# From the up part on, SP issues a pair of weight pieces only once the pair two places ahead has landed

**Profile.** How to read it: one execution, slowest core, us unless ns; L and a number is a source line. 1 busy time by engine, 2 the same in 40 slices (tenths; PEclk the granted TensorE clock), 3 DMA queues, 4 the chain that set the end, 5 groups by cost and what they waited for, 6 DMA issues and landing times.

```text
span 309.1 us, 3452 instructions; the slowest of 8 cores (302.4 to 309.1 us)
## 1 busy us (share of the span) xinstructions
PE 285.5 (92%) x1255; PEld 182.8 (59%) x1255; DVE 172.0 (56%) x278; ACT 156.4 (51%) x246; POOL 1.5 (0%) x7
## 2 busy tenths in 40 slices
PE   2789998699999999999999999988989999999973
PEld 2578867568778888888888844875333333333210
DVE  0599999867899999997899413273111000000001
ACT  2599963945788888889987232573110000000000
POOL 0000000000000000001000000000000000000000
PEclk9979999956999999999999999998788888888867
DMA  7999999958989999999999999999999999999961
GB/s 179 341 350 332 345 312 342 339 210 228 312 277 297 292 329 344 345 344 345 347 331 330 338 351 320 349 340 342 346 347 346 336 347 335 342 312 334 287 235 34
DMA packets 16080, 96.66 MB, mean 313 GB/s; under 512 B 1920, under 2 KB 2432, under 8 KB 5824
## 3 DMA queue, kind: packets, MB, share of 16 engines
q1 hardware_dynamic: 16064, 96.45, 93.6%
HBM read 96.18 MB, written 0.26 MB: 312 GB/s over the span
## 4 chain that ended last, share of the span: by engine, by line
PE 71%; DVE 16%; DMA 9%; issue 1%; ACT 1%; SPq 0%; DVEq 0%
PE bank L1272 22%; PE bank L1236 12%; PE bank L1238 11%; PE bank L1237 11%; DMA w_raw_late<-in_W 7%; DVE w_lo L521 6%; PE bank L1535 3%; DMA w_raw<-in_W 2%; PE bank L1509 2%; PE bank L1467 1%; PE bank L1410 1%; DVE hid_lo L885 1%; PE bank L1400 1%; PE bank L1655 1%; PE bank L1399 1%
## 5 line engine op out<-in xcount | busy, mean ns | idle before, releaser
L521 DVE TENSOR_TENSOR w_lo<-w_raw,w_hi 128x1024 fp32r<-128x1024 f32 (+1 forms) x92 | 105.8, 1194 | 4.6 <-ACT w_hi L623 4.3
L623 ACT ACTIVATE w_hi<-w_raw 128x1024 fp32r<-128x1024 f32 (+1 forms) x92 | 92.6, 1039 | 10.4 <-PE bank L1238 8.7
L1236 PE MATMUL bank<-w_hi,xg_hi 128*128 128x512 f32 (+1 forms) x96 | 38.9, 405 | 1.5 <-DVE w_lo L521 1.2
L1236 PE MATMUL bank<-w_hi,hid_hi 128*128 128x512 f32 x96 | 39.2, 408 | 0.0
L1238 PE MATMUL bank<-w_lo,hid_hi 128*128 128x512 f32 x96 | 38.4, 400 | 0.0
L1237 PE MATMUL bank<-w_hi,hid_lo 128*128 128x512 f32 x96 | 38.4, 400 | 0.0
L1237 PE MATMUL bank<-w_hi,xg_lo 128*128 128x512 f32 (+1 forms) x96 | 37.7, 392 | 0.0
L1238 PE MATMUL bank<-w_lo,xg_hi 128*128 128x512 f32 (+1 forms) x96 | 37.6, 391 | 0.0
L1272 PE MATMUL bank<-w_raw,xg 128*64 128x512 f32 x104 | 26.9, 670 | 0.0
L1236 PEld LDWEIGHTS bank<-w_hi,xg_hi 128*128 128x128 f32 x96 | 18.8, 195 | 6.4 <-DVE w_lo L521 2.8
L1201 DVE SCALAR_TENSOR_TENSOR x<-bank,small,x 128x256 f32<-128x256 f32 x2 | 0.9, 480 | 37.5 <-PE bank L1272 37.5
(11 more groups left out here) (214 smaller groups left out, 295.9 us busy)
## 6 DMA issues: line engine op xcount, KB each, us to landing
w_raw<-in_W SPq DMA_DIRECT2D x65, 1024.0 KB, 14.8
w_raw_late<-in_W SPq DMA_DIRECT2D x14, 1024.0 KB, 22.6
w_raw<-in_W SPq DMA_DIRECT2D x8, 512.0 KB, 28.8
w_raw_late<-in_W SPq DMA_DIRECT2D x6, 512.0 KB, 20.8
w_raw<-in_W SPq DMA_DIRECT2D x2, 768.0 KB, 14.3
w_raw<-in_W SPq DMA_DIRECT2D x4, 256.0 KB, 6.9
memT<-in_memT_d SPq DMA_DIRECT2D x1, 1024.0 KB, 15.6
w_raw<-in_rows_d SPq DMA_DIRECT2D x1, 768.0 KB, 26.9
```

The source lines that it names most:

```text
L521: eng.tensor_tensor(part(w_lo, h % SPLIT, name), part(w_raw, raw_slot(h), name), part(w_hi, h % SPLIT, name).bitcast(F32), ALU.subtract).t ...
L623: act.activation(part(w_hi, h % SPLIT, name), part(w_raw, raw_slot(h), name), ACT.Copy).then_inc(w_hi_done, 1)
L1236: pe.matmul(o, hi, wh, start=start, stop=False)
```

**Old kernel.**

| | before |
|---|---|
| median of 3 runs | 312.78 us |
| the profiled execution's own time | 311.24 us |
| span of its slowest core (core 1) | 309.1 us |
| spans of the 8 cores | 302.4 to 309.1 us |
| mean granted clock, cores 0 to 3 / 4 to 7 (medians) | 0.927 / 0.975 |
| TensorE busy | 285.5 us (92%) |
| VectorE / ScalarE busy | 172.0 / 156.4 us |
| read from HBM | 96.18 MB, 312 GB/s over the span |

**Reference program.**

```python
for i in range(DEPTH):                                   # DEPTH = 2
    h = rms_norm(x, ln_mix[i])
    if i % 2 == 0:
        proj = h @ a_w_in[j]                             # gMLP spatial gating
        ...
    else:
        proj = h @ b_w_in[j]                             # sliding-window attention with sinks
        ...
    cross = memory_cross_attention(xq, mem, ln_mem[i], w_mem_kv[i], xq_norm[i], xk_norm[i])
    x = x + jnp.concatenate([tok, cross], axis=-1) @ w_out
    h = rms_norm(x, ln_mlp[i])
    x = x + jnp.square(jax.nn.relu(h @ w_up[i])) @ w_down[i]
```

**Change tried.**

`UP0_0.0` is piece 28, so `EVEN_FROM` is pair 14. From pair 15 to pair 83 SP now waits, behind the wait for the free place, until pair i-2 has landed in all 16 parts, and issues pair i then. The 12 pieces at the end each wait until the piece four places ahead has landed. Order, sizes, places and all other engines stay as they are.

```diff
+EVEN = 2
+EVEN_FROM = PIECES["UP0_0.0"][0] // LOAD
...
                     sp.wait_ge(turn_done, TURN["DN0_1"] + 1)
+                if i > EVEN_FROM:
+
+                    wait_loaded(sp, LOAD * (i - EVEN))
                 buf, s = raw_place(pair * LOAD)
                 sp.dma_start(buf[:, s:s + LOAD, 0:n], W[i, :, :, 0:n]).then_inc(w_loaded[pair], 16)
...
                 wait_free(raw_pair(h // LOAD)[1] * LOAD + h % LOAD)
+                wait_loaded(sp, h - LOAD * EVEN)
                 load_single(h, w_single[FIRST + i])
```

**Predicted.** It took the DMA stream and TensorE as almost equally long, side by side. A gain of 0 to 2 us at the end and perhaps 1 us of small gaps gave 312.5 us, within 308.5 to 319.

**After the run.** The kernel now needs 9.0% more time.

| | before | after |
|---|---|---|
| median | 315.32 us (6 runs) | 340.69 us (6 runs, 337.79 to 342.18) |
| ratio to before, 95% interval | | 1.090 (1.083 to 1.096) |
| the profiled execution's own time | 311.24 us | 341.48 us |
| span of its slowest core | 309.1 us (core 1) | 339.4 us (core 3) |
| spans of the 8 cores | 302.4 to 309.1 us | 326.2 to 339.4 us |

The account below looks back on a forecast made before the run.

Parts of the forecast that it names:

- The stream and TensorE are almost equally long: Where the change acts, TensorE is busy without a gap (120-140, 240-250 us) and the DMA engines run at 337-344 GB/s.
- a fixed part of 1.9 us: Per load: estimated from the small table load, which landed in 2.4 us, 0.5 us of it transfer at full rate.
- The margin of 1.1 us: At each pair's issue: about 3.05 us of the previous pair's data still queued covers 1.9 us fixed time, sparing about 1.1.
- The slowest of the 16 queues never runs dry: During the limited pair loads: the slowest queue keeps data and sets each landing; the others may idle at no cost.
- Even queues can give back up to 2 us at the end: From 270 us on: TensorE waits only 2.0 us for loads on the slowest core, the ceiling of the gain there.
- The strongest way to slower: Each of 69 pairs loses 0.15 us or more, about 10 us, giving 323 us; slower by over 2% had chance 0.21.
- its two conditions: For the loss in each pair: fixed time above 3.05 us under eight cores' load, or queue lags changing between pairs.

**Why the prediction was wrong.**

It said 312.5 us, within 308.5 to 319, most likely no change. Measured were 340.69 us, 9.0% more. The main cause is that two pairs in flight do not keep the stream of weight loads (the DMA stream) full: each pair of 1.05 MB then takes 3.6 us instead of 3.1 to 3.2 us, and the stream was full from 100 us to almost the end and set the end, so the loss adds up to 28 us. This is shown: with the limit raised from two pairs to three, and every wait for all 16 parts kept, the kernel took 312.24 us, ratio 1.002 (0.999 to 1.005).

Point by point:

- *The stream and TensorE are almost equally long, and the stream is full all the while.* Right. The DMA share was 1.00 at 334 GB/s from 100 to 180 us. So bytes not carried there are never made up. With the limit on layer 0's pairs alone the kernel took 4.6% longer, although TensorE was busy without a gap until 160 us; with it on layer 1's alone, 4.2%.
- *While pair i is issued, the pair ahead still has 3.05 us of data in the queue, which covers a fixed part of 1.9 us with 1.1 us to spare.* **This is the step that failed.** The fixed part was taken from a load of 163.5 KB at the start of the kernel, with little else in the queues. That size was not far off: with one pair in flight a pair landed after 4.9 us, of which 2.95 us are its packets on one engine, so 1.95 us are fixed (2.4 us if every packet had taken the 309 ns that most took). What failed is the cover. At the moment of an issue not 1.05 MB of the pair ahead were left but 0.84 MB, in one case in ten 0.52 MB or less, and they are spread unevenly over the 16 engines: the first part of a pair landed 1.7 us before the last, in the median. An estimate from these figures: the quickest engine has 2.5 - 1.7 = 0.8 us of the pair ahead left when the issue is released, and even with nothing in its way the first packet of a new pair started only 0.93 us after the issue, and the 16th at 1.7 us. In the trace 15.3 of the 16 engines were busy at the issue and 13.1 at 1.5 us after it; with three pairs in flight they stayed at 15.8 or more. The margin of 1.1 us was worked out from means, and an issue waits for the slowest part. Together a landing takes 7.1 to 7.2 us where the full stream needs at most 2 x 3.05 = 6.1 us: the first part comes 5.3 us after the issue instead of 4.4 with one pair in flight, and the last part 1.7 us after the first instead of 0.5. By the Trainium skill, "DMA: Bandwidth & Descriptors", the section on the anatomy of one DMA, a fixed part of about 2 us lies mostly in the confirmation that the last byte has landed; that figure is for loads issued by GpSimd. For the loads of this case, issued by SP, the size of 1.95 us agrees and the place does not: 0.93 us lay ahead of the first packet and 0.34 us behind the last.
- *The slowest of the 16 queues never runs dry, so the others may idle at no cost.* The second half is wrong. The DMA engines were idle for a share of 0.09 of the stretch from 100 to 300 us; of 3.6 us per pair that is 0.3 us, more than half of the loss. The rest is that the engines carried less while busy (about 287 / 0.91 = 315 GB/s, before 333 / 0.99 = 336): a packet of 8 KB took 413 ns in the mean of that stretch, before 386 ns. Whether the slowest queue itself ran dry stays open, since the records do not tell which engine carried a packet. The landings also came less evenly: half of the gaps between two pairs lay outside 2.6 to 4.4 us, where before half lay outside 2.9 to 3.5 us.
- *Even queues can give back up to 2 us at the end.* The queues did become more even: the parts of a pair landed within 1.3 to 1.7 us (medians of the eight cores) instead of 1.7 to 5.0. But with three pairs in flight, where they land within 2.1 us on the slowest core and the stream is full, the time stayed at 1.002 of before. Evenness was worth nothing that was measured.
- *The strongest way to slower: each of 69 pairs loses 0.15 us, about 10 us in all, 323 us.* This named a loss in every pair, and its size was three times too small. Of its two conditions the first, a fixed part above 3.05 us, was not met (1.95 to 2.4 us); the unequal lags of the queues were. From pair 30 to the last piece the stream took 211.5 us instead of 183.6 us, which is 0.47 us for each of the 59 MB in it. Pairs 15 to 30 lost little (pair 30 landed at 121.0 us; before, at 118.2 us on the slowest core and 116.8 us on the same core), probably because there the places of the ring held the loads back before as well.
- SP's own part is nothing: it issued 0.06 us (median) after the landing that it waited for.

What stays open is how the growth of a landing from 4.9 to 7.1 us divides, above all why the packets became slower. Three things can make it up: packets that crowd each other in the core's own queues, the other cores' traffic at the same HBM, and parts that lag in turn. Most packets in every run took 309 ns, at which the 16 engines together would carry 424 GB/s, far over the 334 to 345 GB/s that eight cores held at a share of 1.00; so some packets are held up. By the Trainium skill, "HBM Reference", the section on specifications, the two cores that share an HBM stack get about 358 GB/s each when both stream, and one alone about 425 GB/s. The 334 to 345 GB/s of this case lie 4 to 7% under the first figure, and the 424 GB/s are near the second. That would fit bursts of one core in the gaps of its neighbour, but it is not shown: no run here had a core stream alone. An issue released by half of the parts instead of all 16 would have separated the lag of the slowest part from the depth; it was not tried, so it is shown that two pairs in flight with a wait for all 16 parts are too few, and not that two pairs are too few however they are released.

**What to carry to other kernels.**

Before limiting the loads in flight, work it out: bytes in flight over the landing time *at that depth* must exceed the rate of the full stream, and the landing time at a shallow depth has to be measured in the loaded kernel, since it is not the short load's time plus the transfer. Here two loads of 1 MB gave 295 GB/s and three gave all of the 340; leave one load more than the mean values ask for, since an issue that waits for the slowest of 16 parts comes after the quicker engines have nearly run out. In a kernel whose stream is full to the end, a gap in it costs its length at the end, even where the compute engines show no idle time next to it.

**What the runs showed of the hardware.**

- A load of 1 MB from HBM with nothing else in its queue landed 4.9 us after the issue on eight busy cores, with little spread: of 69 loads on the slowest core half landed after 4.79 to 4.99 us, five after more than 6 us, the slowest after 7.0 us. The first packet started 0.93 us after the issue, and the load had landed 0.34 us after its last packet.
- Most packets of 8 KB took 309 ns (the quickest 307), 8 of them 2.47 us, so the 16 engines can move an estimated 424 GB/s. From 100 to 300 us the mean was 386 ns in the full stream of the kernel before and 388 ns with three pairs in flight; with two it was 413 ns, longer although less was in flight (397 to 414 ns over the eight cores, before 382 to 387).
- Splitting the same 2 MB in flight finer: the last 12 pieces of 512 KB, four in flight, took 21.4 us for 6.29 MB, 294 GB/s, the same rate as the pairs of 1 MB. But the kernel before carried these last pieces at only 316 GB/s, so the loss there was 7% and not the 12% of the pairs; no run separates the size of the loads from their place at the end.
